# A decoder step on eight cores: the layer norm's return writes its bank in one piece and is evicted by two engines; ScalarE makes the 16-bit short convolution

### What is the reference?

```python
def token_mixer(h, conv4_buf, lru_h0, conv31_buf, p):
    z = h @ p['w_in']
    z_x, z_g, z_v, z_gate = jnp.split(z, ...)
    xc, new_conv4 = causal_dwconv(z_x, conv4_buf, p['lru_conv_w'], p['lru_conv_b'])     # width 4, "short"
    lru, new_h = rg_lru(xc, lru_h0, ...)             # gates: sigmoid(xc @ w_a), sigmoid(xc @ w_x)
    y_lru = jax.nn.gelu(z_g) * lru
    glu = z_v * jax.nn.sigmoid(z_gate)
    c, new_conv31 = causal_dwconv(glu, conv31_buf, p['conf_conv_w'], p['conf_conv_b'])  # width 31, "long"
    y_conf = jax.nn.silu(layernorm(c, p['conf_ln_g'], p['conf_ln_b']))
    out = jnp.concatenate([y_lru, y_conf], axis=-1) @ p['w_out']
    return out, new_conv4, new_h, new_conv31
```

### Which lines change?

The return writes the phases one behind the other (`phases(...)`) and its eviction writes them into token order (`by_phase(...)`); odd blocks are evicted by ScalarE, even ones by VectorE. ScalarE writes `xcb` straight from the bank, ahead of `xc`, and VectorE's copy goes. The order of work in `TURNS` is a new one on TensorE, ScalarE and VectorE; its strings are left out here.

```diff
 # TURNS: new strings for "tensor", "scalar" and "vector"
...
 # tensor_program, mix_gates
-                pe.wait_ge(*dve_mix("xcb", si, sid, c))
+                pe.wait_ge(*act_mix("xcb", si, sid, c))
...
 # tensor_program, mixer
-                    b = bank(("conf", si, sid, d), dve_mix, "conf", si, sid, d)
+                    b = bank(("conf", si, sid, d), act_mix if d % 2 else dve_mix, "conf", si, sid, d)
                     pe.wait_ge(*act_mix("silu", si, sid, d))
                     for p in range(4):
-                        ins = group(by_phase(b[:, :n])[:, p, :], [(back[:, p, 3 - f:131 - f], g.Gp[d % 2][:, f, :jn]) for f in range(4)])
+                        ins = group(phases(b[:, :n])[:, p, :], [(back[:, p, 3 - f:131 - f], g.Gp[d % 2][:, f, :jn]) for f in range(4)])
...
                         if d == 0 and k >= 8:
-                            pe.wait_ge(*dve_mix("conf", si, sid, k - 8))
+                            pe.wait_ge(*(act_mix if k % 2 else dve_mix)("conf", si, sid, k - 8))
...
 # scalar_program, the short convolution
                 act.wait_ge(*pe_mix("cv4", si, sid, c))
                 if c:
+                    act.wait_ge(*pe_mix("li", si, sid, c - 1))
+                act.activation(out=g.xcb[:, :n], in_=ps[bank_of["cv4", si, sid, c]][:, :n], func=AF.Identity, bias=V("lru_conv_b", c),
+                               scale=1.0).then_inc(*act_mix.up("xcb", si, sid, c))
+                if c:
                     act.wait_ge(*dve_mix("u1", si, sid, c - 1))
                 act.activation(out=g.xc[:, :n], in_=ps[bank_of["cv4", si, sid, c]][:, :n], func=AF.Identity, ...)
...
 # scalar_program, mixer
-                for d in range(8):
-                    ... silu of block d ...
+                for d in range(10):
+                    if d < 8:
+                        ... silu of block d, as before ...
+                    if d >= 3 and d % 2:
+                        yield end(sid, si, "mx", "ls", d - 2)
                         act.wait_ge(*pe_mix("back", si, sid, d - 2))
+                        act.activation(out=by_phase(g.big[:, 6 + d, :n]), in_=phases(ps[bank_of["conf", si, sid, d - 2]][:, :n]), func=AF.Copy).then_inc(
+                            *act_mix.up("conf", si, sid, d - 2))
...
 # vector_program, mix_back
-                yield t_xc(sid, si, c) + 0.6
-                dve.wait_ge(*act_mix("xc", si, sid, c))
-                if c:
-                    dve.wait_ge(*pe_mix("li", si, sid, c - 1))
-                dve.tensor_copy(out=g.xcb[:, :n], in_=g.xc[:, :n]).then_inc(*dve_mix.up("xcb", si, sid, c))
...
 # vector_program, mix_tail
+                dve.wait_ge(*act_mix("xc", si, sid, c))
                 dve.wait_ge(*act_mix("ti", si, sid, c))
...
 # vector_program, mixer
-                    if d >= 2:
+                    if d >= 2 and d % 2 == 0:
                         yield end(sid, si, "mx", "ls", d - 2)
                         dve.wait_ge(*pe_mix("back", si, sid, d - 2))
-                        dve.tensor_copy(out=g.big[:, 6 + d, :n], in_=ps[bank_of["conf", si, sid, d - 2]][:, :n]).then_inc(
+                        dve.tensor_copy(out=by_phase(g.big[:, 6 + d, :n]), in_=phases(ps[bank_of["conf", si, sid, d - 2]][:, :n])).then_inc(
                             *dve_mix.up("conf", si, sid, d - 2))
```

More of the change, by code:

```diff
@@ L44 @@
     "tensor": turns(
[L45 to L48, removed]
@@ L49 @@
-        "ab2ababababababab2aba5ba2ba2b4ab3aba2b4abababababababa2babababababababababababababababab2a3ba4bab8a3ba4b2aba3b2ab2a3b2a2b2abab2aba3b2a2b2aba"
-        "b2aba2bab2ab5a8ba3b2ab2ab2ab2abababab2aba2ba3ba2ba7bab7a3b2ababa2bab2ababababab2ab2aba2b3aba2baba2bababa3bab7a2b3abababababababababababababa"
-        "bababababababababababab4"),
-    "scalar": turns(
[L53 to L60, removed]
@@ L61 @@
-    "vector": turns(
[L62 to L67, removed]
+        "a20b19abmabm10aba6m2ab2ab3abababababababab2a3ba3ba2bab7a2ba4bab3a3b2ab2a3b2ab2a3b3aba3b2ab2a3b2ab2a2b3a2b5a9ba2b2ab2ab2ab2abababab2aba2ba3ba"
@@ new lines @@
+        "2ba4b2ab3abab2a5b4aba2bab2asas2bas2b2s2asb2ab2aba2bab4ab2sa2ba2bsa3sb3sb5a4sbabasb2a2basb2a2sb2a2basb2a2basbabasb2a2bab2ababasbasbasb2asbasa"
+        "sbsabsbsa3basa4sb3sb3sb2ababababababababababababababa7babab2abab2abababababab3a3ba3ba2b8a10b7aba3b3aba3b3aba3b3a2ba2bab2a5b9a7ba3bababababab"
+        "ababab3aba2baba2ba2b2a10b2a2b3ab2a2ba2b5abab2abab2ab2ab2abab2aba2baba2babab2a2b3ab4aba2b4ababababababa6bababababab2ababab2ababababab2a3ba3ba"
+        "2ba7ba2b2ab5abab5ababababababababab5abababababababababab2a3ba4bab8a3ba4b2aba3b2ab2a3b2ab2a3b2ab2a3b3aba3b2ab2a2bab2ab5a7ba4bab2ab2ab2abababa"
@@ new lines @@
+        "b2abababa5ba4ba3bababa3b2ab3a3b6abababab2ab2ab2aba2b3aba2baba2bababa3b5ab3a2b3ababababababababababababababababababababababababab4"),
+    "scalar": turns(
+        "a21b20am6bm3abm8ambma6m2ab2ab3ababababababababa3ba4bababab4ab4a2becac3babeb2fc2ac3edabd3fcbac4deadbdfd2c2bac3ad2bded2fbc2ac3edabd4fcbcac3eda"
+        "bd4fcbcdbcdc2ed3c2bfc3d2cfd3ad2ad3a3da9b3abab3ab3ab3ababababababa3ba2ba2babab2ababab2abababa8b4aba3bab2asasb2asb3sab3ab3aba2bab2ab2ababasaba"
+        "ba3b2sb7a4sbabab2a2basb2a2b2a2basb2a2bababasb2a2bab2abababasbab2asba2sbabasa2baba2sa3b4sb5ababababababababababababababa7babab2abab2ababababa"
+        "bababa2ba3baba2b9a4ec2acecabc5b3fdbd3abafecdbcdcdc2d2a2fbecdbcdcdc2d2a2fbecdbcdcdc2d2a2ebfc2ac3bdaded3cbcec3fcdbcdfcdc2d2cbd2fd3ad2ad3a3da6b"
+        "a2bab2abab2abab2abab2a2bab2aba2ba2ba2babab2ab3abab2ababa15bab5abab2ab2ab3ab3ab3ababa2baba2baba2b2ab2ab3ab5a2ba2b4ababababababa6bababababab2a"
+        "babab2abababababa3ba4bababa7babab7a2bab5ababababababababab5ababababababababababa3ba4babab9a4b2ec2ac2babefc2ac3edabd3fcbac4deadbd2fdcbac4dead"
+        "bdfd2c2bac3ad2bded2fbc2ac3edabd4fcbcec3dbdcfcd2cdc2bd2cfd3ad2ad3a3da6ba2babababab3ab3ab2abababababa3ba2ba2baba4ba2bab2a8b5aba4b6ababab2ab3ab"
+        "3ab3aba2b2a2baba2baba2b2abab3ab5a2ba2b3ababababababababababababababababababababababababab4"),
@@ new lines @@
+    "vector": turns(
+        "a20b19abm8abm8ambma6m2ab8a16b8a2ea2e2b8cacacb2efb2fec2a2fcedbdbdfecacac2fcdedb2dfec5a2fd2b2ed3fec2a2fc3edbdbd3fec2a2fc3edbdbd3fecfcdb2dc3ed3"
+        "c4fcfdcdcad3fad2a3d3a3da3da2bab13a16b16a8s2b2s2b6a8sb8a8sb8a4babasb2a2bab2a2sb2a2bab2a2basbabab2a2bab4s4a8sb8sa8sb8ababababababababababababa"
+        "baba7bab7a8b8a8b8a2ea2e2c2a2ecebcbcfcb2f2db2d2a2fe2fcdb2cdc3da2fe2fcdb2cdc3d3a2fe2fcdb2cdc3d3a2efefc2a2c3b2d2e2d3c2ec3f2cdb2cdf2c3d3c2dadfd3"
+        "ad2a3d3a3d2a3ba2bab12a16b8a8b16a16b8a4b8a2b4ababababababa6babababab8a23b8a4b8ab5ababababababababab5ab4a8b8a8b8a2ea2b2e2c2a2fcb2efec2a2fcedbd"
+        "bdfecacac3fdedb2dfecacac3fdedb2fd3ec2ac3afd2b2ed3fec2a2fc3edbdbd3fecfcec3db2dcf2cd3c3dcdfcad3ad2a3d3a3d2a3ba2bab12a16b8a4b8a4b8a16b8a4b8a2b3"
+        "abababababababababababababababab4a8b8"),
@@ L989, in mixer @@
                 rstd_of("lnrstd", si, "ln", g, g.qsum[:, :jn], jn, 1.0)
-                for d in range(8):
-                    yield start(sid, si, "mx", "ls", d) - 1.0
-                    tables(SILU)
-                    act.wait_ge(*dve_mix("t", si, sid, d))
-                    if d >= 2:
+                for d in range(10):
+                    if d < 8:
+                        yield start(sid, si, "mx", "ls", d) - 1.0
+                        tables(SILU)
+                        act.wait_ge(*dve_mix("t", si, sid, d))
+                        if d >= 2:
+                            act.wait_ge(*pe_mix("back", si, sid, d - 2))
+                        for f in range(4):
+                            ins = act.activation(out=g.Gp[d % 2][:, f, :jn], in_=groups(g.c[d][:, :n])[:, f, :], func=AF.Silu,
+                                                 bias=phased[:, 2, d, f:f + 1], scale=phased[:, 1, d, f:f + 1])
+                        ins.then_inc(*act_mix.up("silu", si, sid, d))
+                    if d >= 3 and d % 2:
+                        yield end(sid, si, "mx", "ls", d - 2)
                         act.wait_ge(*pe_mix("back", si, sid, d - 2))
[L996 to L999, removed]
+                        act.activation(out=by_phase(g.big[:, 6 + d, :n]), in_=phases(ps[bank_of["conf", si, sid, d - 2]][:, :n]), func=AF.Copy).then_inc(
+                            *act_mix.up("conf", si, sid, d - 2))
                 yield from post(si, "mx", g, "out", lambda d: V("g_mix_post", d))
```

### What does the profiler show before the change?

One profiled execution on the slowest core, in us unless ns is written; L12 is line 12 of the kernel. 1 busy time (PEld: TensorE's weight loads), 2 busy tenths in 40 slices (PEclk: granted clock), 3 DMA queues, 4 the chain that ended last, 5 costly groups with the idle time before them and its releaser, 6 DMA issues.

```text
span 2126.2 us, 41698 instructions; the slowest of 8 cores (2112.4 to 2126.2 us)
## 1 busy us (share of the span) xinstructions
PE 1895.9 (89%) x14744; PEld 1228.6 (58%) x14744; DVE 899.9 (42%) x2061; ACT 1023.0 (48%) x1935; POOL 221.0 (10%) x421
## 2 busy tenths in 40 slices
PE   6889898859989989988869999999999885999996
PEld 3455466645657756756656556656655654655663
DVE  2220457774352152156774342052116777345213
ACT  2232458775643231248886631251234888565122
POOL 1010011100021110001100001001010110000100
PEclk9999899979989989989979999999998997999998
DMA  9599547724399999656864545576553764424541
GB/s 182 95 171 159 85 78 135 128 55 80 73 176 168 171 177 181 109 90 112 143 116 70 126 74 100 90 149 112 97 102 55 128 116 80 79 41 80 100 70 68
DMA packets 78072, 234.91 MB, mean 110 GB/s; under 512 B 8080, under 2 KB 25360, under 8 KB 77456
## 3 DMA queue, kind: packets, MB, share of 16 engines
q0 software_dynamic: 60048, 208.53, 58.4%
q1 hardware_dynamic: 17824, 23.71, 3.9%
HBM read 428.78 MB, written 13.38 MB: 208 GB/s over the span
## 4 chain that ended last, share of the span: by engine, by line
PE 74%; DVE 10%; ACT 6%; DMA 5%; issue 4%; DVEq 0%; POOL 0%; ACTq 0%; SPq 0%; POOLq 0%
PE ps L554 60%; PE ps L723 5%; DMA ring<-wgu 3%; PE ps L576 2%; PE ps L660 1%; ACT L856 1%; PE ps L569 1%; DVE x_b L1128 1%; DVE yg_b L1126 1%; PE ps L637 1%; PE ps L648 1%; PE ps L563 1%; DMA ring<-taps 1%; DVE yg_a L1109 1%; DVE x_a L1128 1%
## 5 line engine op out<-in xcount | busy, mean ns | idle before, releaser
L554 PE MATMUL ps<-yg_a,ring 128*128 128x384 bf16 x2976 | 525.0, 334 | 19.7 <-DMA ring<-wgu 9.4
L554 PE MATMUL ps<-yg_b,ring 128*128 128x384 bf16 (+1 forms) x2976 | 458.1, 310 | 7.0 <-DVE Gp_a L1151 3.4
L554 PEld LDWEIGHTS ps<-yg_a,ring 128*128 128x128 bf16 x2976 | 295.4, 100 | 224.8 <-issue 46.8
L554 PEld LDWEIGHTS ps<-yg_b,ring 128*128 128x128 bf16 x2976 | 290.3, 98 | 151.4 <-issue 11.6
L856 ACT ACT_TABLE_LOAD x173 | 222.0, 1283 | 4.1 <-PEq L311 1.1
L554 PE MATMUL ps<-big_a,ring 128*128 128x384 bf16 x1248 | 214.6, 326 | 0.0
L554 PE MATMUL ps<-big_b,ring 128*128 128x384 bf16 (+2 forms) x1504 | 201.2, 286 | 4.9 <-DMA ring<-kTs 2.5
L1138 DVE TENSOR_TENSOR big_b<-Cp_b,ps 128x384 bf16<-128x384 f32 (+1 forms) x132 | 67.2, 509 | 291.6 <-PE ps L554 279.0
L908 ACT ACTIVATE Cp_a<-ps 128x384 f32<-128x384 f32 x132 | 64.7, 490 | 253.7 <-PE ps L554 243.8
L1138 DVE TENSOR_TENSOR big_a<-Cp_a,ps 128x384 bf16<-128x384 f32 x132 | 72.5, 553 | 250.7 <-PE ps L554 249.8
L554 PEld LDWEIGHTS ps<-big_b,ring 128*128 128x128 bf16 x1504 | 129.9, 98 | 67.1 <-issue 7.6
(11 more groups left out here) (263 smaller groups left out, 2443.7 us busy)
## 6 DMA issues: line engine op xcount, KB each, us to landing
ring<-wgu POOLq DMA_DIRECT2D x132, 512.0 KB, 10.5
ring<-wd POOLq DMA_DIRECT2D x66, 512.0 KB, 6.3
ring<-win POOLq DMA_DIRECT2D x48, 512.0 KB, 9.6
ring<-taps POOLq DMA_DIRECT2D x48, 512.0 KB, 7.9
ring<-wout POOLq DMA_DIRECT2D x24, 512.0 KB, 9.9
ring<-kTs POOLq DMA_DIRECT2D x16, 512.0 KB, 15.8
ring<-vs POOLq DMA_DIRECT2D x16, 512.0 KB, 15.4
ring<-taps POOLq DMA_DIRECT2D x24, 256.0 KB, 7.4
```

Of the source, the lines that this page charges most:

```text
L554: ins = pe.matmul(out, l, m, start=(k == 0), stop=(k == n - 1))
```

### What were the times without the change?

| | before |
|---|---|
| median of 3 runs | 2129.95 us |
| profiled execution, its own time | 2127.77 us |
| its span on the slowest core (core 3) | 2126.2 us |
| granted TensorE clock, mean of the cores | 0.943 to 0.951 |
| busy TensorE / VectorE / ScalarE | 1895.9 / 899.9 / 1023.0 us |
| chain of waits: TensorE, VectorE, ScalarE, DMA, issue | 74%, 10%, 6%, 5%, 4% |

### Did it help?

About level: a run takes 0.45% less time than it did.

| | before | after |
|---|---|---|
| executions with an undisturbed clock | 2126.34 to 2132.79 us (median 2130.57 of 7) | 2121.98 and 2120.11 us |
| ratio after / before, 95% interval | | 0.9955 [0.9937, 0.9973] |
| profiled execution, its own time | 2127.77 us | 2121.98 us |
| its span on the slowest core | 2126.2 us (core 3) | 2120.4 us (core 7) |
| busy TensorE / VectorE / ScalarE | 1895.9 / 899.9 / 1023.0 us | 1878.8 / 885.6 / 1054.1 us |

The change is faster by 0.45%: 0.0045 of 2130.57 us is 9.6 us, with an interval of 5.8 to 13.4 us. In five of its seven executions one die was granted a clock of 0.78 to 0.84 and the time was 2295 to 2386 us; comparisons here leave such executions out, and with them the one trace of the return alone, taken at 0.85 to 0.87 on every core.

The account below looks back on a forecast made before the run. TensorE was taken to bound the kernel, with 74% of the span on it by the chain of waits. Half b's return 10, half a's return 5 and the 16-bit copy 2 sum to 17 us, so 2113 us, likely 2096 to 2129.

Parts of the forecast that it names:

- Half b's return, 10 us forecast: Token mixer, half b's return matmuls, wholly on the chain of waits: writing the bank in one piece saves about 10 us.
- price of 53 ns per matmul: Return matmul's expected time with the bank written in one piece, taken from the sort's 20.3/384, against 82 ns strided.
- the forecast's 13 us variant: Half b's return: 13 us saved instead of about 10 if the matmul falls to its 40 ns of columns at full clock.
- Half a's return, 5 us forecast: Token mixer, half a's return, on the chain only at its start: 1 to 2 us saved per pass, 5 in all.
- The eviction's price, 0.3 us forecast: Return's evictions, which take over the stride: 0.3 us more each, at most 1 us per pass beside half a's return.
- The 16-bit copy, 2 us gained in the forecast: Short convolution: its 16-bit output comes one step sooner, gaining 2 us, against 48 more ScalarE activations.
- the forecast's counter-case: Mixer: added ScalarE work in its new order delays 48 channel steps by 0.5 us each, 2139 us; chance of slower 0.11.
- The new order, 0 forecast: New order of the engines' work: counted as nothing, though it could cost or give several us.

Follow-up runs that it names:

- the return alone: Kernel before, old order: return matmuls write the bank in one piece, evictions write token order, blocks 1, 3, 5 evicted by ScalarE; 0.995 of before, 10.7 us faster.

### Why the forecast of 2113 us held within its range, and which of its terms were wrong

The change made the kernel 0.45% faster (ratio 0.9955, 95% interval 0.9937 to 0.9973; 9.6 us, to 2120 and 2122 us). The main cause is the layer norm's return: with its matmuls writing the bank in one piece, the evictions writing into token order and three of eight of them on ScalarE, all else as before, the kernel took 0.995 of the time before (0.993 to 0.9969), 10.7 us less. The one piece alone, with VectorE evicting every block, gave 8.7 us (0.9959, 0.9939 to 0.9979), in half b's return, where 32 matmuls took 1.36 us in place of 2.64. The other two parts nearly cancel: the 16-bit copy on ScalarE alone cost 8.7 us (1.0041, 1.0016 to 1.0066), and the new order of work, by the difference between the full change and both parts in the old order (0.9986), gave back 6.6 us. The forecast summed 10 + 5 + 2 = 17 us.

- **Half b's return, 10 us forecast: right, and a little more.** The step was that these matmuls lie wholly on the chain of waits, in turn with half a's output projection, so that their time goes straight into the end. With the one piece alone it did: the stretch with half b's return shortened by 13.2 us over three passes (146.0 to 132.8). The term was sized too small by its price of 53 ns per matmul, taken from the sort as busy time over count. Half a's sorts, in the kernel before, all ran at the full granted clock with their matmuls 42.5 ns apart; in a group of 16 the 206 ns of the last matmul is counted too, and (15 x 42.5 + 206) / 16 is 53 ns. The strided 82 ns (2.64 us / 32, from the chain of waits) have no such end in them. The return ran at 43 ns, near the 40 ns of the forecast's 13 us variant (for which its own product gives 14 us). In the full change the stretch shortened by 12.2 us.
- **Half a's return, 5 us forecast: wrong in sign for the stride.** The step that failed is that TensorE's saving at the start of this stretch would shorten it by 1 to 2 us a pass. VectorE paces it: with the one piece alone, VectorE evicting every block, the stretch grew by 4.8 us over three passes, since the eviction took 1011 ns in place of 553, and TensorE's saving became idle time at a lower granted clock (0.50 in place of 0.83 over half a's return in pass one). The split between the two engines makes up for it: with the stride left as it was, the split alone gave 1.8 us; with stride and split beside the 16-bit copy, in the old order, the stretch was 1.7 us shorter than with that copy alone; in the full change it is 3.1 us shorter than before.
- **The eviction's price, 0.3 us forecast: too small.** The stride in the 16-bit write costs 0.46 us on VectorE (553 to 1015 ns) and 0.54 on ScalarE (468 to 1013). The estimate had come from a strided read. Beside half b's return this cost next to nothing, as forecast. Beside half a's the forecast allowed up to 1 us per pass, but left it out of its sum.
- **The 16-bit copy, 2 us gained in the forecast: the largest miss, 8.7 us lost.** The step that failed is to take the 4.2 us that half b's gate matmul waited on VectorE's copy as gain. That matmul waits for two things, the copy and a PSUM bank that ScalarE's gelu frees. With the copy alone moved to ScalarE, the gate's waits over both halves kept their sum of 24.4 us: of 6.6 us behind VectorE's copy, 4.0 were now spent behind ScalarE's and 2.6 more behind the gelu. The 7.4 us that the row before puts down to VectorE's sum `qsum_b` were the gelu's already: 7.3 us stood there with the copy moved, and both times the matmul started 0.25 us after the gelu. The loss itself lies in the rest of the three convolution stretches, 10.6 us longer in the median: 4 to 5 us more busy time, at a granted clock of 0.956 for 0.964, and 6 us more idle time, more of it behind the gelu. This fits the forecast's counter-case, ScalarE's added work holding up the channel steps, at 8.7 us / 48 = 0.18 us a step and not 0.5, but no run separates that work from an order made without it.
- **The new order, 0 forecast: 6.6 us gained.** It wasn't run without the copy, and the figure holds one more block evicted by ScalarE. In the traces, against both parts in the old order, it shortens the start by 17.1 us, lengthens the convolutions by 14.2, and gives 4.1 in the return and 3.1 elsewhere. Which of its moves carries this is open.

So the range held because two misses of about 7 to 11 us (the copy, the order) ran against each other, while the term that carries the result had the right mechanism; that they nearly cancelled is luck. What the one piece is worth within the new order is open: with the stride put back into the matmuls' output, the kernel took 0.9977 (0.9951 to 1.0002), 4.7 us more than the full change but with overlapping intervals, while in the traces it ended 9.7 us later; half b lost 10.1 us and half a won 2.8.

The Trainium skill, in "SBUF — State Buffer", the note on cachelines under "Door 1: The DMA port swizzle", says that PSUM has 8-byte lines and that any non-contiguous PSUM pattern slows matmuls markedly; the trace agrees, with 82 ns strided and 43 ns in one piece. The same note gives SBUF 16-byte lines and calls a stride free as long as at least two accesses hit a line; here the eviction wrote 16-bit elements four apart, two to such a line, and took 1015 ns for 553. For this write the measurement decides: the stride was not free.

### What carries over to other kernels?

A stride has to lie somewhere; put it on the engine that has slack in that very stretch, and look at each stretch by itself, since the same move gave 13.2 us in one return and cost 4.8 in the other. When an instruction waits on several releasers, the last one in the profile is only the first to remove: look for the next (here a PSUM bank behind ScalarE) before booking the wait as gain. The one named can also be wrong: see when each input was ready, and how soon after which of them the instruction started. Work that is moved to an engine whose releases other engines wait for can cost more than it saves where it came from. Compare costs that were read the same way: busy time over count holds the end of the last matmul in every short group, a step of the chain doesn't.

### What did the runs show of the hardware?

- A 128x384 eviction into 16-bit elements four apart takes the same on both engines, 1015 ns on VectorE and 1013 on ScalarE, where the plain ones differ (553 and 468 ns).
- A return matmul of 96 columns into 32-bit elements four apart costs TensorE 82 ns at the full granted clock, in one piece 43 ns.
- Where TensorE got less work in a stretch paced by others, its granted clock fell too: over half a's return of pass one on the slowest cores from 0.83 to 0.50 (the 1.2 GHz level), where it was busy 14.73 of 17.69 us before and 12.50 of 18.87 with the bank written in one piece and VectorE evicting every block. By busy time over count, half a's return then cost 32.7/384 = 85 ns per matmul over all three passes, where half b's, at the full clock, cost 12.5/256 = 49.
